# Attention with product fills: one fill moved to the front, two value tiles copied by VectorE, four fills at two passes a step

## The chip, the cores and the metric

The kernel runs on all 8 cores of one Trainium2 chip. Core b takes batch element b, and no core speaks to another. The time is that of the slowest core, in microseconds (us). A core has TensorE (PE, matrix products into PSUM), VectorE (DVE), ScalarE (ACT), GpSimd (POOL) and SyncE (SP, which issues the DMAs). Each engine works through its own list of instructions in order, and semaphores tie the lists together.

## The reference

One layer over x of 2048 tokens of 1024 channels, with 256 context tokens, per batch element:

- hx = x * (1 + scale) + shift, and the same for the context; scale, shift and gate come from SiLU(c) @ w_ada.
- hx @ w_in gives the parts: xc, bc, cc, gc (512 channels each), the compressed queries cq (256), the compressed keys and values ckv (128), a rotary key (32), gm (512), and two gates of 1024.
- Queries: RMS norm of cq, times w_uq, 8 heads of 64 + 32 channels, rotary positions on the 32. Keys and values: RMS norm of ckv, times w_ukv, 8 heads of 64 + 64.
- Attention: softmax(q k^T * 96^-0.5) v over 2304 keys (256 of the context, 2048 of x), 8 heads of 64.
- Branches: y_conv = (silu(gc) * bc * conv3(cc * xc)) @ w_out_conv, and y_mla = (silu(gm) * att) @ w_out_mla.
- out = layer_norm(alpha * x + gate * ((sigmoid(g1) * y_conv + sigmoid(g2) * y_mla) @ w_o)).

## The kernel before, in words

There are four stages, each with one function per engine (`sync_n`, `gpsimd_n`, `scalar_n`, `tensor_n`, `vector_n`).

Stage 0 (`scalar_0`, `tensor_0`, `vector_0`, to line 787) modulates x, and makes compressed products, keys and values for the context and for three of the four chunks of x, and the first queries. Its last work is for chunk 3 of the keys: TensorE makes four key products, one sum of squares and four value products (tiles 10 to 13), which lie in PSUM banks 5, 6, 7 and 4. ScalarE copies all value tiles to SBUF (`values`, lines 527 to 530) and counts them in `s_vt`. VectorE's last item of the stage is `norm_keys(4)`, line 732, which normalises the compressed keys of chunk 4.

Stage 1 is attention. It has NK = 144 steps k: 8 quads (4 heads by 512 queries) by 18 key tiles. A step has two halves. `scores(i)` (line 866) makes the scores of one half, 8 matmuls, which are two passes of four 32-column matmuls that run side by side. ScalarE takes the exponential of each half (line 825, 288 in all) from one of two score buffers. `sums(k)` (line 884) makes the denominator and two numerators of the step, 12 matmuls, three passes, in banks 6, 4 and 5. The order on TensorE in step k is:

```
scores(2 * k + 2)
if k in FILL_PARTS:
    fill(k)
scores(2 * k + 3)
...
sums(k)
```

A fill is a piece of some other product, put between the scores: keys and values of the last chunk (k3x, v3x), compressed queries (cq), their sums of squares (sq), queries (q), and the products xc, cc, bc of the convolution. The units stand in `FILL_ORDER` (line 27), and a table gives each step its passes: two in a step, or three where the unit is marked ":3" (cc01, xc11, cc11, xc12), so that a unit of eight passes takes four steps or three. k and v have one pass and q and sq two, so each takes one step. All fills write one bank, 7. So the first pass of unit r waits until unit r - 1 has been emptied (`fill_free`, `s_fe`), and VectorE empties it in `fill_out` (lines 948 to 975).

VectorE's order is written out by step too. In step k it does, in this order: `fill_out` if a unit ends in k; `sums_out` if the quad ends (three copies of sums, line 1019); and what `SQUARE_AT`, `NORM_AT`, `CONV_AT`, `ATTEND_AT` and `GATE_AT` hold for k. `attend` in `ATTEND_AT` is the division of a quad: two reciprocals of 256 columns (line 1026) and two products (line 1030). `gate_term` is line 999. Nothing but the semaphores ties VectorE's list to the steps of TensorE. A step number is only a place in the list.

Before the change cq20 takes steps 0 to 3, k30 to k33 steps 4 to 7, v30 to v33 steps 8 to 11, q10 step 16, cq21 steps 17 to 20, q11 step 21, cc00 steps 22 to 25, q36 step 112, q37 step 113, cc13 steps 114 to 117, and the last unit ends in step 141.

Stages 2 and 3 hold the remaining products, gates, output and layer norm, with TensorE at work nearly without a break.

Of the kernel before, what the change touches and what calls it, by code (L numbers as in the profile page):

```python
# [24 lines left out]


FILL_ORDER = """cq20 k30 k31 k32 k33 v30 v31 v32 v33 xc00 q10 cq21 q11 cc00 sq20 xc01 q12 q13
cc01:3 xc02 q14 cc02 q15 q16 q17 xc03 cc03 cq30 q20 q21 cq31 q22 q23 bc00 sq30 q24 bc01 q25 xc10 q26 q27 cc10 xc11:3 q30 q31 cc11:3 q32 q33 xc12:3
q34 q35 cc12 xc13 q36 q37 cc13 bc02 bc03 bc10 bc11 bc12 bc13""".split()
PASSES = {"q": 2, "sq": 2, "k": 1, "v": 1, "cq": 8, "xc": 8, "cc": 8, "bc": 8}  # L30
FILLS, FILL_PARTS, FILL_END = [], {}, {}
_k = 0
for _u in FILL_ORDER:
    _name, _, _slots = _u.partition(":")
    _what = _name[:-2]
    _each = 3 if _slots else 2
    for _c in range(0, PASSES[_what], _each):
        FILL_PARTS[_k] = (len(FILLS), _c, min(_c + _each, PASSES[_what]))
        _k += 1
    FILL_END[_k - 1] = len(FILLS)  # L40
    FILLS.append((_what, int(_name[-2]), int(_name[-1])))
FILL_AT = {unit: r for r, unit in enumerate(FILLS)}
FILL_BY_DVE = [sum({"sq": 0, "k": 2}.get(unit[0], 1) for unit in FILLS[:r + 1]) for r in range(len(FILLS))]
# [2 lines left out]
ROOT_AT = {2 * k + 3: n for n, k in SQ_END.items()}  # L46


SQUARE_AT = {3: ("cq", 2, 0), 20: ("cq", 2, 1), 59: ("cq", 3, 0), 65: ("cq", 3, 1)}
NORM_AT = {32: 2, 78: 3}  # L50
CONV_AT = {55: ((0, 0), (0, 1)), 61: ((0, 2),), 117: ((1, 0), (1, 1)), 121: ((1, 2),)}
ATTEND_AT = {21: (0, 0, 4), 40: (1, 0, 4), 55: (2, 0, 1), 61: (2, 1, 4), 73: (3, 0, 4), 93: (4, 0, 4), 113: (5, 0, 4),
             129: (6, 0, 4)}
GATE_AT = {16: (0,), 17: (1,), 21: (2,), 25: (3, 4), 32: (5, 6), 35: (7,), 39: (8,)}
# [46 lines left out]
def build_program():  # L101
# [24 lines left out]
    sem = nc.alloc_semaphore  # L126
# [29 lines left out]
    s_kte = sem("even_keys_by_act")  # L156
    s_kto = sem("odd_keys_by_dve")
    s_vt = sem("values_by_act")
    s_t12 = sem("rotary_terms_by_dve")
    s_krc = sem("context_rotary_by_dve")  # L160
    s_krot = sem("rotary_keys_by_pool")
# [204 lines left out]
    def up_bank(key):  # L366
        return bank(4 + UP_AT[key] % 4)
# [116 lines left out]
    def scalar_0():  # L484
        act.wait_ge(s_small, 16)
        act.wait_ge(s_pool_const, 1)
        act.preload_act_table(AF.Silu)
        act.activation(out=cs[:, :, 0:2], in_=small[:, 0:16].rearrange("p (k s) -> p k s", s=2),
                       func=AF.Silu).then_inc(s_cs, 1)
        act.preload_act_table_set("natural_log_exp_and_others")  # L490
        w_cast(0)
        w_cast(1)
        act.wait_ge(s_pool_const, 4)

        def scale_up(i):

            u = STREAM_AT["u", i]
            dst, g = (wukv_bf[:], gkv_sb) if i == 0 else (wuq_bf[:, i - 1, :], gq_sb[:, i - 1:i])
            act.wait_ge(s_wst[u % 3], 16 * (u // 3 + 1))
            act.activation(out=dst, in_=wst[u % 3][:], func=AF.Copy, scale=g).then_inc(s_wca, 1)  # L500

        scale_up(0)

        def square(ci, what, dst, src):
            act.wait_ge(s_px, px_count(ci, what if what == 0 else what + 1))
            act.activation(out=dst, in_=src, func=AF.Square).then_inc(s_sq, 1)

        def rstd(what, ci, dst, width):

            i = SUMS.index((what, ci))  # L510
            act.wait_ge(s_ss, i + 1)
            if what == "sk" and ci:
                act.wait_ge(s_ckvn, ci)
            if what == "sq":
                act.wait_ge(s_cqn, 2 * (ci - 1))
            act.activation(out=dst, in_=up_bank((what, ci, 0))[:, :dst.shape[1]], func=AF.Ln, bias=consts[:, 0:1],
                           scale=1.0 / width).then_inc(s_ln, 1)
            act.wait_ge(s_ln, i + 1)
            act.activation(out=dst, in_=dst, func=AF.Exp, scale=-0.5).then_inc(s_rs, 1)

        def even_keys(ci):
            k0, W = KCH[ci][0:2]
            for c in range(4):
                act.wait_ge(s_ktmm, 4 * ci + c + 1)
                act.copy(out=kT[0:64, 2 * c, k0:k0 + W], in_=up_bank(("k", ci, c))[0:64, :W]).then_inc(s_kte, 1)

        def values(ci):
            for kt in range(KCH[ci][2], KCH[ci][2] + KCH[ci][3]):
                act.wait_ge(s_vmm, kt + 1)
                act.copy(out=vals[:, kt, :], in_=up_bank(("v", ci, kt))).then_inc(s_vt, 1)  # L530

        def square_keys(ci):
            W = KCH[ci][1]
            if ci:
                act.wait_ge(*up_mm_count(("sk", ci - 1, 0)))
            square(ci, 0, sqk[:, :W], px_bank(ci, 0)[:, :W])

        def square_queries(ci, h):
            if ci >= 2:
                act.wait_ge(*up_mm_count(("sq", ci - 1, 0)))  # L540
            square(ci, 1 + h, sqq[:, h, :], px_bank(ci, 2 + h))

        square_keys(0)
        rstd("sk", 0, rsk[:, :NCTX], 128.0)
        w_cast(2)
        w_cast(3)
        square_keys(1)
        even_keys(0)
        rstd("sk", 1, rsk[:], 128.0)
        values(0)  # L550
        scale_up(1)
        square_queries(1, 0)
        square_queries(1, 1)
        rstd("sq", 1, rsq[:], 256.0)
        scale_up(2)
        for ci in range(2, 4):
            square_keys(ci)
            if ci == 3:
                rstd("sq", 2, rsq[:], 256.0)
            even_keys(ci - 1)  # L560
            rstd("sk", ci, rsk[:], 128.0)
            values(ci - 1)
            if ci == 2:
                square_queries(ci, 0)
                square_queries(ci, 1)
        square_keys(4)
        even_keys(3)
        rstd("sk", 4, rsk[:], 128.0)
        values(3)
# [131 lines left out]
    def vector_0():  # L701
# [25 lines left out]
        def norm_keys(ci):  # L727
            W = KCH[ci][1]
            dve.wait_ge(s_rs, SUMS.index(("sk", ci)) + 1)
            if ci >= 2:  # L730
                dve.wait_ge(s_vmm, KCH[ci - 2][2] + KCH[ci - 2][3])
            dve.tensor_tensor(out=ckvn[ci % 2][:, :W], in0=px_bank(ci, 0)[:, :W], in1=rsk[:, :W], op=ALU.mult).then_inc(s_ckvn, 1)
# [50 lines left out]
        odd_keys(3)  # L783
        rotary_terms(4)
        norm_keys(4)

    sync_0(), gpsimd_0(), scalar_0(), tensor_0(), vector_0()


# [51 lines left out]
    def tensor_1():  # L841
# [44 lines left out]
                                    stop=(kt == 17))  # L886
                ins.then_inc(s_pv, 1)

        def fill(k):

            r, c0, c1 = FILL_PARTS[k]
            what, a, b = FILLS[r]
            if c0 == 0:
                if r:
# [9 lines left out]
            for c in range(c0, c1):  # L904
                for m in range(0, 128, 32):
# [15 lines left out]
                    else:  # L921
                        w = wbf[(4 + 3 * a + ("xc", "cc", "bc").index(what)) % 5]
                        ins = pe.matmul(fill_ps[m:m + 32, :], lhsT=w[:, c * 128 + m:c * 128 + m + 32],  # L923
                                        rhs=hxT[:, c, b * 512:(b + 1) * 512], start=(c == 0), stop=(c == 7))
            if k in FILL_END:
                ins.then_inc(s_fmm, 1)

        scores(0)
        scores(1)
        pe.wait_ge(s_vt, 14)  # L930
        for k in range(NK):
            if k + 1 < NK:
                scores(2 * k + 2)
                if k in FILL_PARTS:
                    fill(k)
                scores(2 * k + 3)
            else:
                pe.wait_ge(s_exp, NST - 1)
# [8 lines left out]
    def vector_1():  # L947
# [73 lines left out]
        def attend(quad, step):  # L1021
# [5 lines left out]
            else:  # L1027
# [2 lines left out]
                dve.tensor_tensor(out=attT[:, 2 * (quad % 2) + step - 2, (quad // 2) * 512:(quad // 2 + 1) * 512],  # L1030
                                  in0=att_f[step - 2][:], in1=den[:], op=ALU.mult).then_inc(s_att, 1)

        for k in range(NK):
            quad, kt = divmod(k, 18)
            if k in FILL_END:
# [485 lines left out]
```

## Time and profile before

| | |
|---|---|
| median of 3 runs | 712.1 us (711.72 to 712.21) |
| the profiled execution | 711.48 us, longest span 710.4 us (core 5) |
| TensorE matmul busy | 665.5 us, 94% |
| ScalarE busy | 417.8 us, 59% |
| VectorE busy | 341.2 us, 48% |
| GpSimd busy | 153.8 us, 22% |
| attention on core 5 | first exponential 90.66 us, last step near 382 us |

The busy shares are means over four stages with different limits. In attention ScalarE and TensorE are both busy for nearly the whole time. The text below uses the profile's timelines, which list instructions in order of time, merged where they follow each other without a pause.

### The profile page before, as it was taken

How to read it: one execution, taken by the hardware profiler on the slowest of the kernel's cores; microseconds unless marked ns; L12 is line 12 of the kernel's file. 1: busy time of each engine (PE TensorE's matmuls, PEld its weight loads, DVE VectorE, ACT ScalarE, POOL GpSimd, SP SyncE). 2: the span in 40 equal slices, each digit the busy share in tenths (PEclk: the TensorE clock that was granted, in tenths of full speed). 3: DMA queues.
4: the chain of work that ended last, by engine and by line, in shares of the span. 5: the costliest groups of instructions: out<-in, count | busy, mean ns of one | idle time of the engine just before them, and what ended most of it. 6: DMA issues, size and time to landing. Idle time of an engine off the chain costs nothing.

```text
span 710.4 us, 17522 instructions; the slowest of 8 cores (706.6 to 710.4 us)
## 1 busy us (share of the span) xinstructions
PE 665.5 (94%) x6879; PEld 309.8 (44%) x6879; DVE 341.2 (48%) x443; ACT 417.8 (59%) x502; POOL 153.8 (22%) x120
## 2 busy tenths in 40 slices
PE   2559889999999999999999999999999999999994
PEld 0023334545455545555544444444444444444442
DVE  0035723536346423325334655545345755665568
ACT  1037689999999999999997224433221232232125
POOL 1026520000002000000101443408202232233236
PEclk9999999999999999999999999999999999999998
DMA  8999950232202100000200676825601212222123
GB/s 232 338 327 317 263 126 2 62 91 66 70 5 66 58 2 3 3 3 2 91 3 31 188 232 219 253 86 143 183 2 60 89 60 89 69 80 89 60 90 148
DMA packets 21297, 76.40 MB, mean 108 GB/s; under 512 B 2401, under 2 KB 4961, under 8 KB 19042
## 3 DMA queue, kind: packets, MB, share of 16 engines
q1 hardware_dynamic: 21218, 75.28, 33.8%
q8 instruction: 58, 0.95, 0.5%
q14 instruction: 21, 0.17, 0.1%
HBM read 64.52 MB, written 8.39 MB: 103 GB/s over the span
## 4 chain that ended last, share of the span: by engine, by line
PE 84%; ACT 6%; DMA 4%; SPq 2%; issue 2%; DVE 1%; ACTq 0%; DVEq 0%
PE pb L866 16%; PE pb L1317 16%; PE pb L1074 14%; PE pb L884 12%; PE pb L1350 8%; PE pb L1326 8%; PE pb L923 5%; DMA xst<-x_t 4%; ACT pt L825 4%; PE pb L606 3%; PE pb L919 1%; PE pb L916 1%; SPq L383 1%; SPq L295 1%; PE pb L665 1%
## 5 line engine op out<-in xcount | busy, mean ns | idle before, releaser
L825 ACT ACTIVATE pt<-pb 128x1024 bf16<-128x1024 f32 x288 | 281.0, 1022 | 7.8 <-PE pb L866 3.9
L866 PE MATMUL pb<-qT,kT 128*32 128x512 bf16 x2304 | 181.6, 381 | 3.9 <-ACT pt L825 2.1
L1317 PE MATMUL pb<-hxT,wgt 128*128 128x512 bf16 x512 | 115.6, 379 | 0.0
L1074 PE MATMUL pb<-hxT,wbf 128*128 128x512 bf16 x448 | 96.9, 379 | 0.0
L884 PE MATMUL pb<-pt,vals 128*32 128x512 bf16 x1152 | 91.5, 380 | 0.0
L866 PEld LDWEIGHTS pb<-qT,kT 128*32 128x32 bf16 x2304 | 57.0, 95 | 75.9 <-issue 68.9
L1278 ACT ACTIVATE sgc<-pb 128x512 f32<-128x512 f32 x32 | 19.1, 597 | 104.4 <-PE pb L1317 99.8
L1317 PEld LDWEIGHTS pb<-hxT,wgt 128*128 128x128 bf16 x512 | 50.1, 98 | 60.4
L306 POOL CAST wbf<-wst 128x1024 bf16<-128x1024 f32 x11 | 11.6, 1081 | 276.4 <-PE pb L923 145.5
L1074 PEld LDWEIGHTS pb<-hxT,wbf 128*128 128x128 bf16 x448 | 43.8, 98 | 53.0 <-issue 0.4
L923 PE MATMUL pb<-hxT,wbf 128*32 128x512 bf16 x768 | 59.6, 379 | 0.0
L884 PE MATMUL pb<-pt,ones_bf 128*32 128x512 bf16 x576 | 59.3, 381 | 0.0
L1350 PE MATMUL pb<-wo_bf,merged 128*128 128x512 bf16 x256 | 57.2, 379 | 0.0
L1395 DVE TENSOR_TENSOR sgc<-pb,sgc 128x512 f32<-128x512 f32 x32 | 22.1, 691 | 55.3 <-PE pb L1326 52.4
L884 PEld LDWEIGHTS pb<-pt,vals 128*32 128x32 bf16 x1152 | 36.2, 97 | 28.1 <-issue 3.4
L304 ACT CAST wbf<-wst 128x1024 bf16<-128x1024 f32 x13 | 13.6, 1043 | 56.5 <-DMA wst<-w_blk 33.8
L1256 POOL TENSOR_TENSOR mv<-mv,consts 128x1 f32<-128x1 f32 x12 | 17.5, 1456 | 127.3 <-DVE mv L1425 127.3
L1278 ACT ACTIVATE sgl<-pb 128x512 f32<-128x512 f32 x32 | 19.1, 597 | 35.6 <-PE pb L1317 35.6
L1127 ACT ACTIVATE sgm<-pb 128x512 f32<-128x512 f32 x32 | 19.1, 597 | 32.9 <-PE pb L1074 30.7
L1350 PEld LDWEIGHTS pb<-wo_bf,merged 128*128 128x128 bf16 x256 | 25.0, 98 | 30.2
L1258 POOL TENSOR_TENSOR rr<-rr,lnb 128x1024 f32<-128x1024 f32 x12 | 32.7, 2727 | 17.3 <-ACT rr L1266 17.3
L576 PE MATMUL pb<-wa,cs 128*32 128x512 f32 x64 | 15.5, 1057 | 18.8 <-DMA wa<-w_ada 18.8
(141 smaller groups left out, 728.6 us busy)
## 6 DMA issues: line engine op xcount, KB each, us to landing
wst<-w_blk SPq DMA_DIRECT2D x40, 512.0 KB, 5.3
wa<-w_ada SPq DMA_DIRECT2D x8, 1024.0 KB, 17.2
xst<-x_t SPq DMA_DIRECT2D x8, 1024.0 KB, 13.0
out<-rr SPq DMA_DIRECT2D x15, 512.0 KB, 2.7
wst<-x SPq DMA_DIRECT2D x12, 512.0 KB, 3.8
wst<-w_ada SPq DMA_DIRECT2D x8, 512.0 KB, 4.3
wst<-w_o SPq DMA_DIRECT2D x8, 512.0 KB, 4.6
kT<-krot SPq DMA_DIRECT2D x8, 256.0 KB, 8.2
```

What stands on the lines that cost most here:

```text
L606: ins = pe.matmul(px_bank(ci, what)[:, :W], lhsT=wbf[what][:, kc * 128:(kc + 1) * 128], rhs=rhs, start=(kc == 0), stop=(kc == 7))
L825: act.activation(out=pt[i % 4][:], in_=Sps[(i + 1) % 2][:], func=AF.Exp, scale=SM_SCALE).then_inc(s_exp, 1)
L866: ins = pe.matmul(Sps[(i + 1) % 2][m:m + 32, j * 512:(j + 1) * 512], lhsT=kT[:, h0 + j, kt * 128 + m:kt * 128 + m + 32], rhs=qT[:, qc % 2, ...
L884: ins = pe.matmul(out[32 * h:32 * h + 32, :], lhsT=lhsT, rhs=pt[(2 * k + h // 2) % 4][:, (h % 2) * 512:(h % 2 + 1) * 512], start=(kt == 0) ...
L923: ins = pe.matmul(fill_ps[m:m + 32, :], lhsT=w[:, c * 128 + m:c * 128 + m + 32], rhs=hxT[:, c, b * 512:(b + 1) * 512], start=(c == 0), sto ...
L1074: ins = pe.matmul(out, lhsT=wbf[k % 5][:, kc * 128:(kc + 1) * 128], rhs=hxT[:, kc, n * 512:(n + 1) * 512], start=(kc == 0), stop=(kc == 7))
L1258: pool.tensor_tensor(out=rr[s][:], in0=rr[s][:], in1=lnb[:], op=ALU.add).then_inc(s_yp, 1)
L1278: act.activation(out=dst[m % 2][:], in_=gbank(m, t), func=AF.Sigmoid).then_inc(s_sig, 1)
L1317: ins = pe.matmul(gbank(m, t), lhsT=wgt[:, 2 * i + t, kc * 128:(kc + 1) * 128], rhs=hxT[:, kc, n * 512:(n + 1) * 512], start=(kc == 0), st ...
L1326: ins = pe.matmul(gbank(m, t), lhsT=wb[:, j, i * 128:(i + 1) * 128], rhs=src[:, j, n * 512:(n + 1) * 512], start=(j == 0), stop=(j == 3))
L1350: ins = pe.matmul(wbank(m, hf), lhsT=merged[n % 2][:, kc, (m % 4) * 128:(m % 4 + 1) * 128], rhs=wo_bf[:, kc, hf * 512:(hf + 1) * 512], sta ...
L1395: dve.tensor_tensor(out=gate[s][:], in0=gbank(m, t), in1=gate[s][:], op=ALU.mult).then_inc(s_mrg, 1)
```

## The change

1. The table of passes leaves out the first unit (cq20) and starts with step 1. `fill` takes its unit and passes as arguments. The eight passes of cq20 are issued in the prologue: four between `scores(0)` and `scores(1)`, four behind `scores(1)`.
2. Of value tiles 10 to 13, ScalarE copies 12 and 13, and VectorE copies 10 and 11 as the last work of its stage 0. The first fill waits for tile 12 (bank 7), and the loop for all four.
3. The mark ":3" goes from four units, so that each takes four steps.
4. Some tables of VectorE's list are moved: `SQUARE_AT`, `NORM_AT` and one entry of `CONV_AT`. `ATTEND_AT` and `GATE_AT` stay.

After it k30 to k33 are in steps 1 to 4, v30 to v33 in 5 to 8, q10 in 13, cq21 in 14 to 17, q11 in 18, cc00 in 19 to 22, cc03 in 50 to 53, cq30 in 54 to 57, xc11 in 87 to 90, q30 in 91, cc12 in 105 to 108, q36 in 113, q37 in 114, cc13 in 115 to 118, and the last unit ends in step 142.

```diff
-cc01:3 xc02 q14 cc02 ... xc11:3 q30 q31 cc11:3 q32 q33 xc12:3
+cc01 xc02 q14 cc02 ... xc11 q30 q31 cc11 q32 q33 xc12
-_k = 0
+_k = 1
...
+    if FILLS:
+        for _c in range(0, PASSES[_what], _each):
+            FILL_PARTS[_k] = (len(FILLS), _c, min(_c + _each, PASSES[_what]))
+            _k += 1
+        FILL_END[_k - 1] = len(FILLS)
...
-SQUARE_AT = {3: ("cq", 2, 0), 20: ("cq", 2, 1), 59: ("cq", 3, 0), 65: ("cq", 3, 1)}
-NORM_AT = {32: 2, 78: 3}
-CONV_AT = {55: ((0, 0), (0, 1)), 61: ((0, 2),), 117: ((1, 0), (1, 1)), 121: ((1, 2),)}
+SQUARE_AT = {3: ("cq", 2, 0), 18: ("cq", 2, 1), 58: ("cq", 3, 0), 64: ("cq", 3, 1)}
+NORM_AT = {29: 2, 76: 3}
+CONV_AT = {55: ((0, 0), (0, 1)), 61: ((0, 2),), 118: ((1, 0), (1, 1)), 121: ((1, 2),)}
...
         def values(ci):
-            for kt in range(KCH[ci][2], KCH[ci][2] + KCH[ci][3]):
+            first = 12 if ci == 3 else KCH[ci][2]
+            for kt in range(first, KCH[ci][2] + KCH[ci][3]):
...
         norm_keys(4)
+        for kt in range(10, 12):
+            dve.wait_ge(s_vmm, kt + 1)
+            dve.tensor_copy(out=vals[:, kt, :], in_=up_bank(("v", 3, kt))).then_inc(s_vtd, 1)
...
         scores(0)
+        pe.wait_ge(s_vt, 11)
+        fill(0, 0, 4)
         scores(1)
-        pe.wait_ge(s_vt, 14)
+        fill(0, 4, 8)
+        pe.wait_ge(s_vt, 12)
+        pe.wait_ge(s_vtd, 2)
...
+        fill_out(0)
         for k in range(NK):
```

## Rows read from the trace of the kernel before

**Rows 1.** Spans of the cores, with the mean granted clock of TensorE
```profile
core 1: 708.8 us, clock 0.996
...
core 5: 710.4 us, clock 0.995
```
**Rows 2.** Groups by line: out<-in, count | busy us, mean ns | idle before
```profile
L825 ACT ACTIVATE pt<-pb 128x1024 bf16<-128x1024 f32 x288 | 281.0, 1022 | 7.8 <-PE pb L866 3.9
```
**Rows 3.** Timeline of TensorE, core 5: start us, length us, line
```profile
159.58 0.62 PE L919 MATMUL pb<-cqn,wuq_bf 128*32 128x512 bf16 x8
...
161.52 0.83 PE L923 MATMUL pb<-hxT,wbf 128*32 128x512 bf16 x12
...
163.68 0.83 PE L923 MATMUL pb<-hxT,wbf 128*32 128x512 bf16 x12
```
**Rows 4.** Timeline of ScalarE, core 5, start of attention
```profile
88.76 2.03 ACT L530 CAST vals<-pb 128x512 bf16<-128x512 f32 x4
90.66 1.97 ACT L825 ACTIVATE pt<-pb 128x1024 bf16<-128x1024 f32 x2
...
96.21 4.91 ACT L825 ACTIVATE pt<-pb 128x1024 bf16<-128x1024 f32 x5 [0.47 <-PE pb L866]
```
**Rows 5.** Timeline of ScalarE, core 1, start of attention
```profile
91.01 3.86 ACT L825 ACTIVATE pt<-pb 128x1024 bf16<-128x1024 f32 x4
95.14 4.91 ACT L825 ACTIVATE pt<-pb 128x1024 bf16<-128x1024 f32 x5 [0.28 <-PE pb L866]
```
**Rows 6.** Busy us by stretch, core 5: PE, PEld, DVE, ACT, POOL, then clock
```profile
89.00:92.00 3.00, 1.33 (x20) 0.61 (x24) 0.69 (x1) 3.00 (x6) 2.76 (x6) 0.98 0.67 137
92.00:95.20 3.20, 3.20 (x32) 1.29 (x28) 0.00 (x0) 2.13 (x3) 0.79 (x1) 0.50 0.82 180
```
**Rows 7.** Busy us from 89 to 96, cores 0 and 1, clock third from last
```profile
89.00:96.00 7.00, 5.83 (x84) 2.62 (x80) 0.00 (x0) 5.72 (x7) 2.30 (x5) 0.76 0.81 204
...
89.00:96.00 7.00, 4.99 (x85) 2.34 (x88) 0.81 (x2) 6.72 (x10) 3.58 (x6) 1.00 0.59 129
```
**Rows 8.** Timeline of TensorE, core 5, start of attention
```profile
90.07 0.61 PE L866 MATMUL pb<-qT,kT 128*32 128x512 bf16 x8 [0.50 <-DVE ckvn L732]
91.86 1.05 PE L866 MATMUL pb<-qT,kT 128*32 128x512 bf16 x8 [1.17 <-ACT pt L825]
```
**Rows 9.** Timeline of VectorE, core 5, start of attention and key fills
```profile
89.03 0.69 DVE L732 TENSOR_TENSOR ckvn<-pb,rsk 128x512 bf16<-128x512 f32 x1 [0.26 <-ACT rsk L519]
...
109.99 0.68 DVE L959 CAST kT<-pb 64x512 bf16<-64x512 f32 x1 [0.91 <-PE pb L907]
```
**Rows 10.** Timeline of TensorE, core 5, end of attention
```profile
379.34 0.61 PE L866 MATMUL pb<-qT,kT 128*32 128x512 bf16 x8 [0.25 <-ACT pt L825]
```
**Rows 11.** Timeline of VectorE, core 5, steps 17 and 18
```profile
130.59 0.69 DVE L1019 COPY den<-pb 128x512 f32<-128x512 f32 x1 [1.28 <-PE pb L884]
...
132.40 1.27 DVE L999 SCALAR_TENSOR_TENSOR gate_bc<-wst,cs,gate_bc 128x1024 f32<-128x1024 f32 x1
```
**Rows 12.** Timelines of VectorE and TensorE, core 1: a fill that waits
```profile
249.44 0.69 DVE L975 TENSOR_TENSOR vcv<-pb,vcv 128x512 f32<-128x512 f32 x1 [3.71 <-PE pb L923]
...
250.38 0.61 PE L919 MATMUL pb<-cqn,wuq_bf 128*32 128x512 bf16 x8
```
**Rows 13.** Timeline of TensorE, core 5, fill of step 19
```profile
133.27 0.62 PE L916 MATMUL pb<-hxT,wbf 128*32 128x512 bf16 x8
```
**Rows 14.** Timeline of VectorE, core 5, steps 112 and 113
```profile
320.67 0.69 DVE L966 TENSOR_TENSOR qT<-pb,tabq 128x512 bf16<-128x512 f32 x1 [1.25 <-PE pb L919]
322.62 0.69 DVE L966 TENSOR_TENSOR qT<-pb,tabq 128x512 bf16<-128x512 f32 x1 [1.25 <-PE pb L919]
323.23 3.35 DVE L1026 RECIPROCAL den<-den 128x256 f32<-128x256 f32 x2
326.75 1.29 DVE L1030 TENSOR_TENSOR attT<-att_f,den 128x512 bf16<-128x512 f32 x2 [0.17 <-DVE den L1026]
```
**Rows 15.** Timeline of TensorE, core 5, first fill behind q37
```profile
323.82 0.62 PE L923 MATMUL pb<-hxT,wbf 128*32 128x512 bf16 x8
```

More of the change, by code:

```diff
@@ L27 @@
 FILL_ORDER = """cq20 k30 k31 k32 k33 v30 v31 v32 v33 xc00 q10 cq21 q11 cc00 sq20 xc01 q12 q13
-cc01:3 xc02 q14 cc02 q15 q16 q17 xc03 cc03 cq30 q20 q21 cq31 q22 q23 bc00 sq30 q24 bc01 q25 xc10 q26 q27 cc10 xc11:3 q30 q31 cc11:3 q32 q33 xc12:3
+cc01 xc02 q14 cc02 q15 q16 q17 xc03 cc03 cq30 q20 q21 cq31 q22 q23 bc00 sq30 q24 bc01 q25 xc10 q26 q27 cc10 xc11 q30 q31 cc11 q32 q33 xc12
 q34 q35 cc12 xc13 q36 q37 cc13 bc02 bc03 bc10 bc11 bc12 bc13""".split()
@@ L36 @@
     _each = 3 if _slots else 2
[L37 to L40, printed above, removed]
+    if FILLS:
[3 more added lines that the diff above has]
+        FILL_END[_k - 1] = len(FILLS)
     FILLS.append((_what, int(_name[-2]), int(_name[-1])))
@@ L158, in build_program @@
     s_vt = sem("values_by_act")
+    s_vtd = sem("values_by_dve")
     s_t12 = sem("rotary_terms_by_dve")
@@ L887, in sums, with fill @@
                 ins.then_inc(s_pv, 1)
-        def fill(k):
-            r, c0, c1 = FILL_PARTS[k]
+        def fill(r, c0, c1):
             what, a, b = FILLS[r]
@@ L924, in fill @@
                                         rhs=hxT[:, c, b * 512:(b + 1) * 512], start=(c == 0), stop=(c == 7))
-            if k in FILL_END:
+            if c1 == PASSES[what]:
                 ins.then_inc(s_fmm, 1)
         scores(0)
+        pe.wait_ge(s_vt, 11)
+        fill(0, 0, 4)
         scores(1)
-        pe.wait_ge(s_vt, 14)
+        fill(0, 4, 8)
+        pe.wait_ge(s_vt, 12)
+        pe.wait_ge(s_vtd, 2)
         for k in range(NK):
@@ L934, in tensor_1 @@
                 if k in FILL_PARTS:
-                    fill(k)
+                    fill(*FILL_PARTS[k])
                 scores(2 * k + 3)
```

## The prediction

> **What bounds the kernel now.** I read the spans of all cores first. The time is that of the slowest core: core 5 with 710.4 us, while core 1 has 708.8 [rows 1]. The profiled execution took 711.48 us, 1.08 more than its longest span; the median of the runs shown is 712.1, another 0.6 more. I make the sum on spans and add both at the end. Next I read the groups by line: 288 exponentials on ScalarE, 281.0 us, with 7.8 us of idle time in front of them [rows 2]. So the attention stage (first exponential at 90.66 us, last one ended at 381.1 on core 5) looks bound by ScalarE, and it isn't. In the timeline of TensorE the fills of three successive steps start at 159.58, 161.52 and 163.68 [rows 3]. The first interval holds a fill of 8 matmuls (two passes) and is 1.94 us, the second one of 12 (three passes) and is 2.16 us. One pass more costs 0.215 us, and nine passes of 0.215 (four of scores, two of fill, three of sums) make the 1.94. ScalarE needs less: four exponentials without a pause take 3.86 us, (3.86 - 1.02) / 3 = 0.95 from one to the next and 1.89 a step [rows 5]. In this stage TensorE sets the pace and every us that it stands still stays lost. The reader is to see that first, because this change moves who makes TensorE wait.
>
> **Start of attention.** On ScalarE four value copies run from 88.76 us, 0.475 us apart, and then the first exponential at 90.66; the fifth starts at 96.21, 5.55 us after the first. On core 1 the same pair is 91.01 and 95.14, only 4.13 us [rows 4, 5]. The difference is TensorE's clock: on core 5 it was granted 0.50 (1.2 GHz, against 2.4) from 92.0 to 95.2 us, after a stretch in which TensorE was busy for 1.33 of 3.0 us [rows 6]. Over 89 to 96 us five cores of eight have a mean of 0.76, like core 0, and three have 1.00, like core 1 [rows 7]. TensorE's waits there: second scores at 90.07, behind VectorE's key product (89.03 to 89.72), third scores at 91.86, behind the first exponential [rows 8, 9].
>
> With the change ScalarE copies two tiles and not four: the first exponential starts at 90.66 - 2 x 0.475 = 89.7 (its scores are done by then: TensorE stood idle for 0.50 us between them and the second ones at 90.07 [rows 8]). TensorE's first half of the fill waits for the first of ScalarE's copies, 88.76 + 0.57, and starts at about 89.6; four passes, 0.86, then the second scores' waits: about 90.55. That is 0.5 later than before, so the second exponential starts at 91.25 (before 91.57). The second half of the fill ends at 91.85, the third scores start at 91.95, where before they started at 91.86. The two copies of VectorE, at 0.69 us each behind 89.72, end at 91.15 and are covered; if that cover went, each would cost 0.6 us. Step 0 has no fill now, but the scores of step 1 wait for the third exponential and three semaphores more: about 94.15, and the fifth exponential starts at 94.9. So the head start of 0.95 us is spent, and what is left is 94.9 - 90.66 = 4.2 against 5.55 on core 5 and against 4.13 on core 1. The gain is the slow clock, as TensorE now stands still for under 0.5 us between 89 and 92. I take -1.3 on core 5, +0.1 on core 1; bounds -1.9 (the whole head start kept besides) and +0.3.
>
> **Keys.** Four key fills take steps 1 to 4 in place of 4 to 7; their pace is VectorE's (two casts each, and 0.91 us of idle time ahead of a pair [rows 9]). The square of step 3 takes 0.69 us and falls in such a gap: 0, at most 0.1.
>
> **Two passes for three.** Each of the four units has two steps of 2.16 us that become 1.94, the third has two passes already: 8 x 0.215 = -1.72 us. The added steps come out of the four that cq20 left at the front and one at the end: fills are now in steps 1 to 142 in place of 0 to 141. The last step but one gets two passes. Before, TensorE waits there for an exponential before the last scores (0.25 us of idle time at 379.34) after scores of 0.43 us [rows 10]. Two passes, 0.43 us, fit between with less than 0.05 left over: 0.
>
> **The order on VectorE.** It works by a list of steps, and the list is shifted in part: units before the first three-pass unit now end three steps earlier, those after the last one step later. Attention's copies and divisions stay where they were. A fill product starts only when VectorE has emptied the bank of the one before, and it does so in list order. Where a one-step unit meets a long item of VectorE, TensorE waits. I went through all steps; two places collide.
>
> Step 18. q11 was behind cq21 in step 21, and is now in step 18, one step after the sums of the first quad are copied. VectorE there: three copies from 130.59, then the gate term at 132.40 for 1.27 us [rows 11]. q11's result is now queued behind that: start at 133.6, end at 134.3. TensorE sees it 0.25 us later, as where a copy from 249.44 to 250.13 is followed by a fill at 250.38 [rows 12]: 134.55. The fill of step 19 started at 133.27 [rows 13]. +1.3 us; bounds 0.1 (if q11's copy ran ahead of the gate term) and 1.6 (a wait of 0.5 like those in [rows 8] on top of the copy's end, in place of 0.25).
>
> Step 114. Before, q36's product is taken at 320.67 and q37's at 322.62, and then, at 323.23, the division of quad 5 begins: two reciprocals, 3.35 us, and two products up to 326.75 + 1.29 = 328.04 [rows 14]. cc13 came next, takes four steps, and its result isn't there before. Now q36 is in step 113 and q37 in 114, while the division stays in step 113. q36's copy starts at t, the division at t + 0.6, and it ends at t + 5.4; q37 waits for all of it and ends at t + 6.1; TensorE may go on at t + 6.35. It would want to at t + 3.15 (323.82 - 320.67) [rows 14, 15]. +3.2 us, and no slack to take it back, as TensorE sets the pace on both sides. Bounds: +2.5 (if the exponentials that are ready lend their 0.05 a step until the end) and +3.5.
>
> At the other places I find none over 0.1 us: xc11 and cc12 now end one step after the sums' copies, and their result is late by 0.3 us where TensorE has that much; the convolution of step 55 ends just before cq30's product is there. +0.1 together.
>
> **The clock after step 114.** While it waits TensorE has nothing: 3.2 us of standstill between dense stretches. At the start of attention idle stretches of 1.7 us in 3.0 brought core 5 down to 0.50 [rows 6] and did not bring core 1 down [rows 7]. The new gap is longer than any there, so I expect the drop on most cores, though not on all. Its cost by rows: a stretch like that of core 5, 3.2 to 3.4 us, does half the passes, about 8 x 0.215 = 1.7 us. I take +1.7, as the slowest core most likely has it; bounds 0 and 3.4 (two stretches in a row). At the start the price was only 5.55 - 4.13 = 1.4, part of it hidden behind ScalarE; by that the sum would be 0.3 less. The Trainium skill ("TensorE: Matmul & The Clock Gate", section "Terms") has the throttled time times (1 - K/N) as the penalty, half of the slow stretch, which is the 1.7 again. The same page (section "HAM oscillation") tells of a kernel that falls back to the slow clock in each of its waits; by that rule the drop would be certain, and the trace bears it out on five cores of eight.
>
> **Sum.** Core 5: 710.4 - 1.3 - 1.7 + 1.3 + 3.2 + 0.1 + 1.7 = 713.7. Core 1: 708.8 + 0.1 - 1.7 + 1.3 + 3.2 + 0.1 + 1.7 = 713.5. Slowest 713.7, execution 713.7 + 1.1 = 714.8, and with the 0.6 between this execution and the median: 715.4. I say 715.2, since a core in front may miss the drop.
>
> **Rivals.**
> (a) The gap of step 114 is there but the clock stays up: 715.2 - 1.7 = 713.5. For it: core 1, not slowed after a similarly idle stretch. Against it: a gap twice as long, on eight cores at once.
> (b) The other side: VectorE's division doesn't hold TensorE back in step 115, because q37's bank is emptied in time (the division shorter than in the rows, or the order on VectorE not the one that I read). Then 3.2 and 1.7 go, and the kernel is faster: 715.2 - 4.9 = 710.3. It decides once the division takes less than 3.15 - 0.6 - 0.7 - 0.25 = 1.6 us. Against it: its two reciprocals alone take 3.35 us [rows 14].
> (c) The start doesn't gain: the fill's halves come too late for the clock and core 5 stays at 0.50, +1.3: 716.5. For it: TensorE was idle before 88.96 too; against it: eight passes fill the gap.
> (d) The low clock lasts for two stretches after step 114: 716.9.
>
> **Numbers.** Forecast 0.60, (a) 0.15, (b) 0.08, (c) 0.07, (d) 0.07, the rest 0.03 near no change. This kernel's runs tell 0.2%, 1.4 us, from no change: 710.7 to 713.5 is "same". (a) lies on that bound and is halved. Slower: 0.60 + 0.07 + 0.07 + 0.08 = 0.82; same 0.10; faster 0.08. Range 713.0 to 717.0: it holds the forecast's own 714.2 to 716.2, (c), (d) and most of (a), and leaves out (b).
>
> **What would show it.** Exponential 0 to exponential 4 in about 4.2 us with no slow clock at 90 to 95 us; no steps of 2.16 us; a wait of TensorE's fill for VectorE's L966 of 1.3 us near 133 us, and one of 3.2 us near 320 us with the clock at 0.50 behind it. The forecast is wrong if the second wait is under 2 us, or if steps beside it run at 1.89 us and win it back.

## The result, and the profile after

The changed kernel takes 719.3 us, the one before 711.7 (medians of five runs each): a ratio of 1.0095, with an interval from 1.0072 to 1.0118. It is slower, as forecast, but above the range of 713.0 to 717.0. Two of the changed kernel's five runs, in which one half of the chip was disturbed (811 and 812 us), count in its median but not in the ratio, and such runs are left out of all that follows. The other three took 716.65, 718.33 and 719.29 us, so that one of them lies inside the range; the profile is that of the run of 719.29. A later series on another chip gave 715.7 against 710.1, 1.0078 [1.0062, 1.0095]; the two intervals overlap. One batch of experiments, below, ran on a chip where every kernel took some 750 us, so that it gives step times but no ratio.

I call the time from the first exponential to the end of the last one the length of attention; it is 288.4 to 290.5 us on the eight cores before and 294.1 to 300.3 after. What follows it takes 329.2 to 329.5 us in both. So the whole difference is in attention. Step times below are the intervals between the first exponentials of two steps. The fill of step k in TensorE's list stands between the scores of step k + 1, so a wait of the fill of list step 115 (the one behind q37) shows in the time of step 116, and one of list step 19 in step 20.

The spans after, which answer to [rows 1]:

```profile
core 1: 710.9 us, clock 0.994
...
core 3: 718.0 us, clock 0.984
...
core 5: 714.2 us, clock 0.997
...
core 7: 718.2 us, clock 0.986
```

Before, the spans lay within 4 us of each other, now 7.3. Core 1 is 2.1 us longer than before, cores 3 and 7 are over 10 longer. Part of this is the stage ahead, whose length varies: the first exponential starts at 87.5 to 89.4 us, where it was 88.8 to 91.0, and only 0.95 of that is the two copies. So I compare lengths of attention. Groups by line (out<-in, count | busy us, mean ns | idle before), which answer to [rows 2]:

```profile
L831 ACT ACTIVATE pt<-pb 128x1024 bf16<-128x1024 f32 x288 | 280.5, 1022 | 18.0 <-PE pb L872 15.1
```

ScalarE does the same work and stands idle for 18.0 us in place of 7.8. TensorE keeps it waiting.

**The start.** Timeline of ScalarE on core 3, which answers to [rows 4, 5]:

```profile
87.94 0.63 ACT L521 ACTIVATE rsk<-rsk 128x512 f32<-128x512 f32 x1
88.48 1.06 ACT L533 CAST vals<-pb 128x512 bf16<-128x512 f32 x2
89.42 1.04 ACT L831 ACTIVATE pt<-pb 128x1024 bf16<-128x1024 f32 x1
90.88 1.02 ACT L831 ACTIVATE pt<-pb 128x1024 bf16<-128x1024 f32 x1 [0.42 <-PE pb L872]
92.18 1.94 ACT L831 ACTIVATE pt<-pb 128x1024 bf16<-128x1024 f32 x2 [0.27 <-PE pb L872]
```

Two value copies, not four, and the first exponential follows 0.94 us after the first copy (before 1.90 us). The fifth follows 4.96 us after the first, on every core. The clock, on core 5, in the windows view (busy us by engine; the granted clock is the third number from the end), answers to [rows 6]:

```profile
88.00:92.00 4.00, 3.69 (x65) 1.84 (x68) 2.62 (x5) 3.31 (x6) 3.41 (x6) 1.00 0.33 75
92.00:96.00 4.00, 3.54 (x64) 1.36 (x56) 1.48 (x3) 3.73 (x5) 0.18 (x1) 1.00 0.95 166
```

TensorE is busy for 3.69 of 4 us where it was for 1.33 of 3, and the clock stays at 2.4 GHz (granted 1.00). No core has a slow clock here any more.

**The two waits for VectorE.** Waits of TensorE on core 3 from 120 to 380 us (total us, times, longest):

```profile
PE pb L928 <- DVE qT L975: 4.0, 2, 2.9
PE pb L928 <- issue: 2.3, 1, 2.3
PE pb L872 <- ACT pt L831: 0.7, 3, 0.3
```

Before, the same view of this core has only the last kind (1.0 us, five times). The first line is the two collisions of the forecast. VectorE, core 3, around them (answers to [rows 11, 14]):

```profile
129.78 1.28 DVE L1008 SCALAR_TENSOR_TENSOR gate_bc<-wst,cs,gate_bc 128x1024 f32<-128x1024 f32 x1
130.97 0.69 DVE L975 TENSOR_TENSOR qT<-pb,tabq 128x512 bf16<-128x512 f32 x1
...
323.95 0.69 DVE L975 TENSOR_TENSOR qT<-pb,tabq 128x512 bf16<-128x512 f32 x1 [1.25 <-PE pb L924]
324.56 3.36 DVE L1035 RECIPROCAL den<-den 128x256 f32<-128x256 f32 x2
328.09 1.29 DVE L1039 TENSOR_TENSOR attT<-att_f,den 128x512 bf16<-128x512 f32 x2 [0.17 <-DVE den L1035]
329.30 0.68 DVE L975 TENSOR_TENSOR qT<-pb,tabq 128x512 bf16<-128x512 f32 x1
```

and TensorE behind them (answers to [rows 13, 15]):

```profile
131.91 0.61 PE L928 MATMUL pb<-hxT,wbf 128*32 128x512 bf16 x8 [1.07 <-DVE qT L975]
...
330.24 1.04 PE L928 MATMUL pb<-hxT,wbf 128*32 128x512 bf16 x8 [2.95 <-DVE qT L975]
```

q11's copy (130.97) stands behind the gate term, q37's (329.30) behind the whole division, and each fill starts 0.25 us after its copy has ended. The fill of 330.24 has its eight matmuls in 1.04 us in place of 0.62: the clock has fallen. Windows on core 3 and then, in the next fence, on core 5:

```profile
326.00:330.00 4.00, 1.29 (x24) 0.44 (x16) 3.81 (x5) 2.42 (x3) 0.00 (x0) 0.92 0.00 0
330.00:336.00 6.00, 5.76 (x56) 2.50 (x60) 0.00 (x0) 2.05 (x2) 0.00 (x0) 0.50 0.01 3
```

```profile
330.00:336.00 6.00, 6.00 (x120) 3.00 (x108) 1.35 (x2) 5.93 (x8) 0.00 (x0) 1.00 0.01 3
```

Core 3 was at 1.2 GHz for these six us and got 56 matmuls done, core 5 stayed at 2.4 GHz and got 120. The step of this fill, 1.94 us before, takes 5.08 where the clock stays (cores 4 and 5) and 6.4 to 7.0 where it falls (the other six).

**What the forecast did not have.** The second line of the waits: 2.3 us "issue", in the middle of a fill. Timeline of TensorE on core 3, step 68:

```profile
227.12 0.59 PE L928 MATMUL pb<-hxT,wbf 128*32 128x512 bf16 x5
229.99 0.40 PE L928 MATMUL pb<-hxT,wbf 128*32 128x512 bf16 x3 [2.28 <-issue]
230.12 0.99 PE L872 MATMUL pb<-qT,kT 128*32 128x512 bf16 x8
```

Five matmuls of eight, and then TensorE waits for nothing that another engine owes it. Nor is a semaphore between the fifth and the sixth. The clock falls behind this one too (the scores of 230.12 take 0.99 us in place of 0.62). Core 7 has the same in step 131:

```profile
359.70 0.61 PE L872 MATMUL pb<-qT,kT 128*32 128x512 bf16 x6
363.15 0.39 PE L872 MATMUL pb<-qT,kT 128*32 128x512 bf16 x2 [2.84 <-issue]
```

Step 68 takes 2.1 to 5.9 us in place of 1.94, step 131 up to 5.2. The two longest cores are those that have the worst of it: over steps 68 and 69 core 3 loses 4.3 us, over steps 131 to 133 core 7 loses 4.9. What else happens there: on core 3 GpSimd turns three weight blocks into bf16 one after the other, which frees three buffers, and SyncE issues three loads of 512 KB. GpSimd after, then the same before:

```profile
220.06 3.01 POOL L308 CAST wbf<-wst 128x1024 bf16<-128x1024 f32 x3 [10.63 <-PE pb L921]
```

```profile
221.47 3.47 POOL L306 CAST wbf<-wst 128x1024 bf16<-128x1024 f32 x3 [10.85 <-PE pb L916]
```

and the DMA view, after, core 3, first from 217 to 227 us, where queue 8 does not appear, then its row from 227 to 229 (packets, MB, share of the 16 DMA engines):

```profile
q1 hardware_dynamic: 290, 1.09, 42.7%
issues: line engine op xcount, KB each, median us to landing
wst<-w_blk SPq DMA_DIRECT2D x3, 512.0 KB, 6.7
...
q8 instruction: 1, 0.02, 4.7%
```

Queue 8 brings TensorE's own instructions, one packet of 16 KB for each block of the program: 58 packets in the whole run for the 14,821 instructions that TensorE has in the trace of this core, so 256 to a block. From 217 to 227 us none started. The starts of these packets, from the DMA records of core 3, with the step of attention in which each fell:

```
before:  208.43 (59)   216.06 (63)   221.97 (66)   230.38 (70)    three weight loads from 222.6
after:   210.34 (59)   216.70 (62)   227.05 (67)   231.37 (68)    three weight loads from 221.2
```

Before, the packet of 221.97 starts just ahead of the three loads. After, it would be due near 223.4, as one comes every 6.7 us in the mean (4.6 to 9.3 in the attention of the kernel before), falls among them and starts at 227.05; TensorE stands from 227.7 to 230.0. On core 7 the three casts run at 350.95 (there they answer to bc03), the packets are 349.95 and 360.90 us, and the stall of [2.84] is around the second.

### The profile page after: what moved, and what is told of

Read it like the earlier page. It is cut to its first block, busy times and chain, and to the rows that moved or that the text cites. A ratio compares the mean times of both kernels' runs of the same rounds, so it can differ in the third digit from the quotient of the medians.

```text
span 718.2 us, 17524 instructions; the slowest of 8 cores (710.9 to 718.2 us)
## 1 busy us (share of the span) xinstructions
PE 668.2 (93%) x6879; PEld 310.6 (43%) x6879; DVE 340.4 (47%) x445; ACT 416.6 (58%) x500; POOL 148.7 (21%) x120
## 4 chain that ended last, share of the span: by engine, by line
PE 85%; DMA 5%; DVE 3%; issue 3%; SPq 2%; ACT 1%; POOL 1%; DVEq 0%; ACTq 0%; POOLq 0%
PE pb L872 18%; PE pb L1327 15%; PE pb L1084 13%; PE pb L890 13%; PE pb L1336 8%; PE pb L928 6%; PE pb L1360 6%; DMA xst<-x_t 4%; PE pb L609 2%; PE pb L924 1%; PE pb L921 1%; SPq L385 1%; SPq L297 1%; DVE kT L746 1%; PE pb L668 1%
## 5 line engine op out<-in xcount | busy, mean ns | idle before, releaser
L928 PE MATMUL pb<-hxT,wbf 128*32 128x512 bf16 x768 | 61.5, 384 | 5.2 <-DVE qT L975 4.0
L928 PEld LDWEIGHTS pb<-hxT,wbf 128*32 128x32 bf16 x768 | 23.9, 97 | 23.7 <-issue 8.2
```

## The experiments

The edits are told against the changed kernel, if not said otherwise. My theory at the start: the excess over the forecast is TensorE's instruction blocks, which arrive late when three weight loads stand ahead of them, and the two waits for VectorE cost what was forecast. The rival: the excess is the two waits and the clock drops behind them, and "issue" only their after-effect.

**The first four** ran on the chip where the kernel before took 751.8 us, as TensorE's clock there was granted 0.81 for long stretches.

`div114`: the division one step later, behind q37's copy.

```diff
-ATTEND_AT = {... 73: (3, 0, 4), 93: (4, 0, 4), 113: (5, 0, 4),
+ATTEND_AT = {... 73: (3, 0, 4), 93: (4, 0, 4), 114: (5, 0, 4),
```

> The changed kernel with one number other: the division of quad 5 stands in step 114 of VectorE's list, not in 113. Theory A (VectorE's list holds TensorE back at step 115 and the standstill then costs the clock): step 116 goes from 5.1 to 6.9 us back to 1.94, no granted clock of 0.50 near 325 us on any core, and the time falls by 3.1 (the standstill) plus 1.4 (the clock, on most cores): about 4.5 us, to some 714 us. The stalls inside fills at steps 68 and 131 stay. Rival B (the standstill covers others, so that what it takes is given back later): it falls by less than 2 us.

`gate19`: the second gate term two steps later, behind q11's copy.

```diff
-GATE_AT = {16: (0,), 17: (1,), 21: (2,), ...
+GATE_AT = {16: (0,), 19: (1,), 21: (2,), ...
```

> The changed kernel with the second gate term in step 19 of VectorE's list, not in 17. Theory A: q11's copy is no longer queued behind it, step 20 goes from 3.19 to 1.94 us, -1.25 us on every core, time about 717.3. Rival B (q11's copy is late by the copies of the sums alone): step 20 stays above 2.6 us.

`spread`: four casts of GpSimd, and with them the loads that they release, held back until later units are done. TensorE's list is untouched.

```diff
+        late = {8: ("bc", 0, 0), 9: ("q", 2, 5), 12: ("bc", 1, 0), 13: ("bc", 1, 1)}
...
+            if k in late:
+                pool.wait_ge(s_fmm, FILL_AT[late[k]] + 1)
```

> The changed kernel, with GpSimd's weight casts 8, 9, 12 and 13 each held back by some steps, so that the three 512 KB weight loads behind steps 64 and 127 are issued some steps apart and not within 3 us. Theory A (TensorE's standstills inside fills at steps 68 and 131, 1 to 5 us and different from core to core, are its instruction loads waiting behind these transfers): both steps return to below 2.4 us on all cores, the loads of instructions come every 6 to 7 us there, and the time falls by 2 to 4 us, to some 716. Rival B (a wait on a semaphore of the fill itself or a slow clock comes first): the two steps stay as they are. Rival C (the position in the instruction list alone does it): likewise unchanged.

`all3`: the three edits together.

> The changed kernel with all three edits: division in step 114, gate term in step 19, weight casts apart. Theory A: the three costs are all that makes the change slower, so the kernel beats the one before by the start (1.3 to 1.5 us on cores that had the slow clock there) and the four units (1.7 us): 709 to 710 us against 711.7. Rival B (something else in the change costs too): 711.5 or more.

Measured: 747.9 (`div114`), 751.5 (`gate19`), 751.5 (`spread`), 748.2 us (`all3`). Windows of core 0 of `div114` show why differences of a few us drown here (TensorE's matmuls in brackets, clock third from the end):

```profile
144.00:159.00 15.00, 15.00 (x284) 8.21 (x276) 6.15 (x8) 14.79 (x16) 0.00 (x0) 1.00 0.14 39
159.00:174.00 15.00, 15.00 (x236) 8.51 (x230) 7.86 (x10) 13.20 (x14) 1.04 (x1) 0.81 0.15 47
```

The number and place of such stretches varies. In the stretches at 1.00 each edit did its part: with `div114` steps 112 to 117 take 11.66 us, as before the change, and no clock drop follows; with `gate19` step 20 takes 2.00 us where it took 3.19; with `spread` step 68 takes 1.94 us on cores 0 to 3. The times themselves settle nothing, so all was run again elsewhere.

**The changed kernel again, all three edits, and two edits of the kernel before**, on one chip (before: 710.12 us).

`changed2`: no edit.

> The changed kernel once more, to stand beside the others of this call. Expected: 717 to 719 us against 711.7 of the kernel before; step 116 of 5.1 to 6.9 us, steps 68 and 131 above 2.8 us on most cores.

Measured: 715.68 us, 1.0078 [1.0062, 1.0095]. That is below the 717 to 719 expected. Attention takes 294.1 to 296.7 us. Step 68 has 2.66 to 3.77 us, in no core the 5.93 of the first run, and step 131 is over 2.8 us on three cores only, so the stall for instructions differs from run to run while the two waits for VectorE do not. That this is the whole difference between the two series is not shown: the kernel before differs by 1.6 us between them too.

`all3b`: the kernel of `all3`.

> The changed kernel with the division in step 114, the gate term in step 19 and the weight casts apart, again. Theory A (these three costs make the whole loss): 709 to 710 us against 711.7 of the kernel before. Rival B (something else costs too): 711.5 or more.

Measured: 708.40 us, 0.9971 [0.9959, 0.9983]. Its attention takes 287.9 to 289.9 us. So the three edits take away 715.7 - 708.4 = 7.3 us, and the kernel is 1.7 faster than the one before, where the gains of the sum alone are 1.6 (core 1) to 3.0 (core 5). Small stalls are left: step 17 has up to 3.03 us and step 27 up to 3.18.

`split_only`: the kernel before, with VectorE copying tiles 10 and 11 and nothing else of the change.

```diff
+            first = 12 if ci == 3 else KCH[ci][2]
...
+        for kt in range(10, 12):
+            dve.wait_ge(s_vmm, kt + 1)
+            dve.tensor_copy(out=vals[:, kt, :], in_=up_bank(("v", 3, kt))).then_inc(s_vtd, 1)
```

> The kernel before, in which only the copies of value tiles 10 and 11 go to VectorE; the fills stay in their steps. Theory A (TensorE sets the pace from the third scores on, which wait for the first exponential): the first exponential comes 0.95 us earlier and with it the third scores, so 0.8 to 1.0 us are gained; the slow clock at the start stays on some of the cores. Rival (the head start is spent as in the changed kernel): under 0.3 us. Time 710.8 us against 711.7, or no change.

Measured: 708.88 us, 0.9975 [0.9965, 0.9986]. ScalarE on core 0:

```profile
87.53 1.05 ACT L532 CAST vals<-pb 128x512 bf16<-128x512 f32 x2
88.48 4.15 ACT L830 ACTIVATE pt<-pb 128x1024 bf16<-128x1024 f32 x4
92.91 4.91 ACT L830 ACTIVATE pt<-pb 128x1024 bf16<-128x1024 f32 x5 [0.28 <-PE pb L871]
```

First to fifth exponential in 4.43 us on this core, 5.8 on cores 1 and 4, which fell to the slow clock. The copies alone thus bring 1.2 us. The eight passes between the first scores cost 0.5 of it on a core whose clock would have stayed up (4.96 against 4.43), and save 0.8 on one whose clock would have fallen.

`burst2`: the kernel before, with the three casts held until TensorE has done the scores of step 68, so that the three loads meet a block of instructions. If the theory holds, the stall appears without anything else of the change.

```diff
+            if k == 8:
+                pool.wait_ge(s_qk, 138)
```

> The kernel before, with GpSimd's weight cast 8 held until the scores of step 68 are done. It frees its buffers some 3 us later than before and so issues three 512 KB weight loads right ahead of the moment at which TensorE's next block of instructions is due. Theory A (an instruction load waits behind the weight loads that are issued just before it): a standstill of 1 to 4 us in a fill or score of steps 70 to 72, which the kernel before does not have, and the next load of instructions late by as much. Rival C (what stalls TensorE in the changed kernel belongs to its order of fills, not to the transfers): no step there above 2.2 us.

Measured: 710.43 us, 1.0005 [0.9996, 1.0015]. Step 71 has 2.65, 3.20 and 3.19 us on cores 0 to 2, 2.38 on two and 2.09 on three. TensorE on core 1:

```profile
235.49 0.61 PE L868 MATMUL pb<-qT,kT 128*32 128x512 bf16 x7
236.94 0.38 PE L868 MATMUL pb<-qT,kT 128*32 128x512 bf16 x1 [0.84 <-issue]
```

But the unchanged kernel before has in this step 2.09 us on four cores, 2.38 on three and 2.65 on core 7, whose waits from 120 to 380 us hold this line:

```profile
PE pb L866 <- issue: 0.3, 1, 0.3
```

So moving the weight loads alone made a stall that was there in small longer, from 0.3 to 0.8 us, and on two cores only. It is smaller than expected: on core 1 the block came 9.1 us after the one before it, not 10.4. By itself this run is weak support, and the time did not move.

**The edits one by one, and one more**, on another chip (before: 710.09 us).

`div114b`, as `div114`:

> The division of quad 5 in step 114 alone, again. Theory A: 4 to 4.7 us off the changed kernel (3.1 of standstill and 1.4 of slow clock behind it): about 711.3 where the kernel before has 710.1 and the changed one 715.7. Rival B: 714 or more.

Measured: 711.57 us, 1.0024 [1.0013, 1.0036], 4.1 less than the changed kernel. The windows of core 3, against the two rows above:

```profile
326.00:330.00 4.00, 4.00 (x80) 2.08 (x76) 1.48 (x3) 3.99 (x5) 0.00 (x0) 1.00 0.02 4
330.00:336.00 6.00, 6.00 (x119) 3.37 (x111) 5.73 (x3) 5.87 (x7) 0.00 (x0) 1.00 0.00 0
```

80 matmuls where the change had 24, then 119 where it had 56; no core has the clock drop. Steps 68 (2.9 to 4.0) and 131 (2.2 to 3.5) stay long. The rival falls: "issue" is no after-effect of the wait.

`gate19b`, as `gate19`:

> The second gate term in step 19 alone, again. Theory A: step 20 at 1.94 us and 1.0 to 1.3 us off the changed kernel, about 714.5. Rival B: step 20 above 2.6 us, 715.7.

Measured: 715.81 us, 1.0083 [1.0066, 1.0099]. Step 20 takes 2.00 in place of 3.19 us on every core (step 24 takes 0.1 more), and the time is that of the changed kernel all the same, not the 714.5 expected. Waits of TensorE on core 1, the longest (120 to 380 us):

```profile
PE pb L928 <- DVE qT L975: 3.0, 1, 3.0
PE pb L928 <- issue: 2.8, 1, 2.8
```

One wait for VectorE has gone, and step 68 has 5.81 us on this core (3.9 too many), step 69 has 2.95. Some 1.1 us are won on each core, and the core that ends last is the one that drew the worst stall.

`spreadb`, as `spread`:

> The weight casts apart alone, again. Theory A (TensorE's instruction loads wait behind weight loads issued together): no stall inside a fill at steps 68 and 131 on any core, and 1.5 to 2.5 us off the changed kernel, about 713.7. Rival C (position in the instruction list): both steps unchanged, 715.7.

Measured: 713.63 us, 1.0051 [1.0036, 1.0066], 2.05 less than the changed kernel. GpSimd, and the waits of TensorE, core 3:

```profile
231.32 1.04 POOL L308 CAST wbf<-wst 128x1024 bf16<-128x1024 f32 x1 [22.47 <-PE pb L931]
246.12 2.48 POOL L308 CAST wbf<-wst 128x1024 bf16<-128x1024 f32 x2 [13.77 <-PE pb L927]
```

```profile
PE pb L931 <- DVE qT L978: 4.0, 2, 3.0
PE pb L875 <- ACT pt L834: 0.7, 3, 0.3
```

The "issue" line is gone, on no core is step 68 or 131 long, and the two waits for VectorE are what they were. Attention takes 292.4 to 294.6 us: the cores have drawn together. A smaller stall has come in step 138 (2.35 to 2.64 us on five cores). Singly the three edits bring 4.1, 2.05 and nothing, together 7.3. That fits a time which the core with the worst stall decides, but no run takes it apart.

`all3_gates`: `all3` with three gate terms moved again, to take away what is left in steps 17 and 27.

```diff
-GATE_AT = {16: (0,), 19: (1,), 21: (2,), 25: (3, 4), ...
+GATE_AT = {18: (0,), 19: (1,), 21: (2,), 25: (3,), 28: (4,), ...
```

> All three edits, and the gate terms 0, 3 and 4 moved to steps 18, 25 and 28 (they free the buffers for 512 KB loads, and steps 17 and 27 still show stalls of 0.3 to 1.2 us on most cores). Theory A (the same mechanism at smaller bursts): steps 17 and 27 fall below 2.1 us on most cores and the time by 0.5 to 1 us against all three edits, 707.6. Rival C: no step changes, or the stalls only move to other steps and the time stays at 708.4.

Measured: 708.96 us, 0.9985 [0.9976, 0.9995]. The long steps 17 and 27 are gone on all cores (2.19 and 2.07 us), but the 707.6 expected was not reached: step 24 grew from 3.01 to 3.87 us, as TensorE waits there 1.2 us for VectorE where it waited 0.4. One wait came for another.

**Moving TensorE's blocks in place of the loads** (before: 709.67 us). That three loads and a stall come and go together might still be due to something else that the loads disturb. These two leave every transfer and every order alone, and put waits that are already satisfied at the start of TensorE's list, so that its blocks of 256 begin elsewhere.

`pad124`: the changed kernel with 124 such waits, which brings the block boundary 1.6 steps forward.

```diff
+        for _ in range(60):
+            pe.wait_ge(s_small, 16)
...
+            for _ in range(8):
+                pe.wait_ge(s_cs, 1)
```

> The changed kernel with 124 waits more at the start of TensorE's list, all on semaphores that are long up and beside its waits for the first weights. Blocks of 256 instructions now end 124 instructions, some 1.6 steps, earlier in the work; transfers stay. Theory A (a block's load that is due just behind the weight loads waits for them): the load that was due in step 66 to 67 is due before the weight loads of step 66, so the step 68 stall (2.4 to 5.9 us) falls below 2.3 us on most cores; the stall of step 131 may move too. Rival C (the stall belongs to the place in the fills or to the data's transfers alone): step 68 unchanged. Time 713 to 716 us by A.

Measured: 713.88 us, 1.0059 [1.0038, 1.0079]. Core 3, GpSimd and then the waits of TensorE:

```profile
219.62 3.01 POOL L308 CAST wbf<-wst 128x1024 bf16<-128x1024 f32 x3 [10.70 <-PE pb L925]
```

```profile
PE pb L932 <- DVE qT L979: 4.1, 2, 3.0
PE pb L876 <- ACT pt L835: 0.7, 3, 0.3
```

The three casts are where they were, the block's packet now starts at 219.84 us, ahead of the three loads (from 220.73), and steps 68 and 131 take 1.94 us on all eight cores. New small ones came in step 5 (2.5 to 3.3 us on six cores) and step 43 (2.5). Together with `spreadb` this shows the cause: either side of the meeting, moved alone, takes the stall away. It is the steps that show it; the interval of the time overlaps that of `changed2`.

`before_pad160`: the kernel before with 160 such waits, to bring a block into its three loads.

> The kernel before with 160 such waits at the start of TensorE's list: its blocks end 160 instructions earlier, which is the same as 96 later, 1.2 steps. Theory A: the block load that was done in step 66, ahead of the weight loads of steps 67 to 70, now falls behind them, and a standstill of 0.5 to 4 us appears in one of steps 67 to 70, where the kernel before has none. Rival C: steps 66 to 70 stay at 1.94 us. Time 711 to 713 us by A, against 710.1.

Measured: 711.24 us, 1.0020 [1.0009, 1.0030]. The expected stall did not come: no step from 67 to 70 is over 2.05 us but one of 2.35 on core 4. The block's packet was about 2 us late, and TensorE didn't stand still. Step 5 (2.4 to 2.7 us) and 129 (to 2.5) grew a little. So not every meeting costs: 2 us late cost nothing here, and some 4 us late cost 2.3 on core 3 of the changed kernel.

**How late is too late** can be read from the records. In the trace's list of TensorE's instructions, the stall of step 68 on core 3 comes after 5,819 of them and that of step 131 on core 7 after 10,683, which is 19 x 256 further. The stall of `burst2` (core 1) comes after 6,075, 256 further than the first, and that of step 43 in `pad124` (core 2) after 4,027, 7 x 256 earlier. So the stalls lie at the ends of blocks, whatever TensorE is doing there, and so they cut a batch of matmuls in two. And TensorE goes on some 1.4 us after the late packet has ended (over some 50 stalls of all runs 1.2 to 1.7, once 0.8):

```
                       packet, us          TensorE goes on
after, core 3          227.05 to 228.54    229.99, 1.45 later
after, core 7          360.90 to 361.81    363.15, 1.34 later
burst2, core 1         234.63 to 235.53    236.94, 1.41 later
pad124, core 2         174.21 to 175.13    176.72, 1.59 later
before_pad160, core 4  228.82 to 229.74    231.12, 1.38 later, no stall
```

In the last row TensorE came to the end of its block just as late as that, and did not stand still: the delay of the packet was free. What decides how long a packet is held stays open.

## Where the prediction held and where it failed

- **Start of attention: held.** 4.96 us from first to fifth exponential on all cores, no slow clock. Counted from the ScalarE operation ahead of the value copies it is 6.44 us on core 3, and before it was 7.99 on core 5 and 6.57 on core 1: -1.55 and -0.13, forecast -1.3 and +0.1. One sentence of "What would show it" is off: its "about 4.2 us" counts from the old first exponential, while the working above it gives 94.9 - 89.7 = 5.2 from the new one; 5.2 is what has to be set against 4.96. In `split_only` the copies alone leave two cores at the slow clock, so the passes between the scores are what keeps it up, as the working has it.
- **Keys, two passes for three: held.** No step of 2.16 us is left of the eight.
- **Step 18: held.** The step of the fill behind it takes 3.19 in place of 1.94 us on all cores, +1.25, forecast +1.3. `gate19b` takes it away in each core.
- **Step 114: held.** +3.14 us on the cores that kept the clock, forecast +3.2.
- **The clock after it: right place, a little too dear.** Six cores of eight fell. One slow stretch cost 1.3 to 1.6 us, forecast 1.7; core 3 had two in a row and paid 2.9, which is rival (d). Removing wait and drop brought 4.1 us, against 3.2 + 1.7 = 4.9 in the sum.
- **"At the other places I find none over 0.1 us": this step failed.** On core 1, which had no stall for instructions, attention is 294.10 - 288.53 - 0.95 = +4.6 us longer, where the 0.95 is the head start of the first exponential; the sum for it was +4.7. That the two agree so well is partly luck: the terms as measured make -0.13 - 1.72 + 1.25 + 3.14 + 1.59 = +4.1, and 0.5 came from small places for which the sum had 0.1. On core 3 the same is 299.35 - 288.39 - 0.95 = +10.0. Of the 5.4 between them 4.3 is steps 68 and 69, and the rest mostly its longer slow clock. I looked at other places for what VectorE's order does to TensorE's fills, and priced the moved units in nothing else. But a unit that ends two steps sooner (cq31: step 63 in place of 65) also lets GpSimd's three casts and SyncE's three loads of 512 KB go sooner, and these moved onto the packet with TensorE's next 256 instructions. Both sides were to be seen in the trace of before: three loads issued within 3 us, and queue 8 with a packet every 6.7 us, one of them 0.6 us ahead of them, and on core 7 the "issue" of 0.3 us in step 71. The change moved the loads forward by about two steps, more than that lead.

The sum also took one core for the slowest and added its terms. After the change the time was decided by stalls that differ from core to core and from run to run, and the slowest of eight cores is later than the sum for any one of them. `gate19b` shows it plainly. `changed2` is +5.6 us over its own kernel before and the first series some +6.8 by its ratio, where the forecast was +3.1.

No rival was the cause. (a) is what cores 4 and 5 did behind step 114, (d) what core 3 did, (b) and (c) did not occur, and the late instructions were not among them.

## What to carry to other kernels

Where an edit shifts when an engine finishes its units, follow every semaphore that counts them, down to the DMAs that they release, and lay those beside the packets of the instruction queue in the trace: a burst of large loads ahead of a block of instructions can stop an engine that waits for nothing else, and the profile calls that "issue". Give the burst a wait that spreads it, and put long items of a side engine behind the short copy that the main engine needs, not ahead of it; here moving one division by a single place in the list was worth 4.1 us. On eight cores, price a stall that varies by the worst core, not by the mean.

## What the runs showed of the hardware

A late instruction packet stops TensorE inside a run of matmuls that share operands and wait for no semaphore, for 0.3 to 2.8 us at a time in these runs, and TensorE goes on some 1.4 us after the packet has ended (1.34 to 1.59 in the rows above). The Trainium skill ("Runtime: NRT & Kernel Launch", section "Instruction fetch mechanics") describes blocks of 16 KiB that the sequencer fetches over its own DMA queue, and calls the cost of crossing into the next one "mostly hidden". The trace agrees on the size and the queue, and for most blocks on the cost; at steps 68 and 131 the measurement decides: not hidden.

One standstill of 2.3 to 3.0 us between dense stretches brought TensorE from 2.4 to 1.2 GHz on most cores but not on all: six of eight at step 116, where all eight stood for 2.95 us, core 3 after step 68 (2.28 us) and core 7 after step 131 (2.84 us). The other cores stood for 1.45 us or less in step 68, and their clock stayed up. Whether it falls differs between cores with the same wait.

On one chip of those used, the clock of eight dense cores was granted 0.81 in stretches of 15 us. The Trainium skill ("TensorE: Matmul & The Clock Gate", section "Seeing it yourself") has a peak-current limiter that takes a die to 13/16 once three of its cores run dense matmuls, and holds it while the load lasts. 13/16 is the 0.81 of the row; on this chip it came and went in turns with 1.00, and on the others the same load left the clock at 1.00 in the rows above.
